# Output projection of the first prompt tile in pieces within the last decode steps, its norm first in the mixing stage, five page slots

## The edit

The first prompt tile's attention output is split into halves (`o_first_halves`) by ScalarE and VectorE in decode step 28. Its output projection, 16 pieces of three matmuls, goes to banks 2 and 3 within `decode`: one piece behind the values of the last item but one, two ahead of the last values, two behind them, two behind the last latent transposes, and nine behind the multiplication by `w_a_uv`. The transposes and scores of decode change banks for it. `mix` begins with that tile's norm, the sample tile comes second, and the tile's own projection and split are gone from it. A page slot is given up for the memory of the halves.

```diff
--- before.py
+++ after.py
@@ -1094,7 +1094,8 @@
 DPAIRS = DEC_BATCH // 2
 ITEMS = DPAIRS * STEPS
 FILLS = DPAIRS * NG
-SLOTS = 6
+SLOTS = 5
+O_SPLIT = 28
 LATENTS = [(0, 0), (0, 1), (1, 0), (1, 1)]
 
 
@@ -1151,6 +1152,7 @@
             return ctx.enter_context(nc.sbuf_tensor(name, shape, dt))
 
         c_st = sb("c_stage", [P, SLOTS - 2, 2, 4, KV_LORA])
+        o0 = sb("o_first_halves", [P, 2, KD, P], F32R)
         m.slot += [c_st[:, i, :, :, :] for i in range(SLOTS - 2)]
         m.r_slot.append(sb("r_stage", [P, 4, 4 * ROPE])[:, :, :])
         ct = sb("c_t", [P, 2, 2, KC, 4 * P])
@@ -1176,11 +1178,11 @@
         pt_ps, pt_ok, pv = s("d_pt_psum"), s("d_pt_ok"), s("d_pv")
         ld_ok, o_ok, li_ok, on_ok = s("ld_ok"), s("o_ok"), s("li_ok"), s("on_ok")
         fo_ps, fo_ok = s("fo_psum"), s("fo_ok")
-        uv = s("uv_psum")
+        uv, o0_hi, o0_lo = s("uv_psum"), s("o0_hi_ok"), s("o0_lo_ok")
 
         block = ctx.enter_context(nc.Block())
-        TB = (0, 1, 2, 7)
-        SB, PB, VB = (3, 4), 5, 6
+        TB = (0, 2, 3, 7)
+        SB, PB, VB = (1, 4), 5, 6
 
         @block.sync
         def _(sp):
@@ -1295,6 +1297,22 @@
                     last = nc.tensor.transpose(ps[:, PB, k * P:(k + 1) * P], on[:, k * P:(k + 1) * P], m.ident[:, :])
                 last.then_inc(fo_ps, 1)
 
+            def out_first(first, end):
+
+                if first == 0:
+                    by_act, by_dve = ct_taken(FILLS, 0)
+                    pe.wait_ge(tr_a, by_act)
+                    pe.wait_ge(tr_d, by_dve)
+                    pe.wait_ge(wo_hi, KD)
+                    pe.wait_ge(wo_lo, KD)
+                    pe.wait_ge(o0_hi, 1)
+                    pe.wait_ge(o0_lo, 1)
+                for i in range(first, end):
+                    half, k, c = i // KD, i % KD, slice(512 * (i // KD), 512 * (i // KD) + 512)
+                    nc.tensor.matmul(ps[:, 2 + half, :], o0[:, 0, k, :], m.wo_hi[:, k, c], start=k == 0, stop=False)
+                    nc.tensor.matmul(ps[:, 2 + half, :], o0[:, 0, k, :], m.wo_lo[:, k, c], start=False, stop=False)
+                    nc.tensor.matmul(ps[:, 2 + half, :], o0[:, 1, k, :], m.wo_hi[:, k, c], start=False, stop=k == KD - 1)
+
             scores(0)
             tiles(1)
             for n in range(ITEMS):
@@ -1304,21 +1322,25 @@
                 transposes(n)
                 if n + 1 < ITEMS:
                     scores(n + 1)
+                else:
+                    out_first(1, 3)
                 values(n)
+                if n == ITEMS - 2:
+                    out_first(0, 1)
                 if step == 0 and q:
                     latent_out(q - 1)
+            out_first(3, 5)
             latent_out(DPAIRS - 1)
+            out_first(5, 7)
 
             pe.wait_ge(c_in[FILLS % SLOTS], 128 * (FILLS // SLOTS) + 16)
             pe.wait_ge(fo_ok, 2 * DPAIRS)
-            by_act, by_dve = ct_taken(DPAIRS * NG, 0)
-            pe.wait_ge(tr_a, by_act)
-            pe.wait_ge(tr_d, by_dve)
             for p in range(PAIRS):
                 for k in range(KC):
                     last = nc.tensor.matmul(ps[:, 0, p * 64:(p + 1) * 64], wuv[:, k, p * P:(p + 1) * P],
                                             olt[:, k, 2 * p:2 * p + 2, :].rearrange("p h t -> p (h t)"), start=k == 0, stop=k == KC - 1)
             last.then_inc(uv, 1)
+            out_first(7, 2 * KD)
 
         @block.scalar
         def _(act):
@@ -1357,6 +1379,8 @@
                     tiles(n + 2)
                 if n + 1 < ITEMS:
                     exp(n + 1)
+                if n == O_SPLIT:
+                    copy(o0[:, 0, :, :], m.ot[:, :, 0:P]).then_inc(o0_hi, 1)
             act.wait_ge(uv, 1)
             copy(m.ot[0:V_HEAD, :, SEQ:TOK], ps[0:V_HEAD, 0, :].rearrange("p (h c) -> p h c", h=PAIRS)[:, :, 0:N_SAMPLE])
             copy(m.ot[V_HEAD:P, :, SEQ:TOK], ps[V_HEAD:P, 0, :].rearrange("p (h c) -> p h c", h=PAIRS)[:, :, N_SAMPLE:64])
@@ -1454,6 +1478,9 @@
                     row_max(n + 1)
                     denominators(n + 1)
                 update(n)
+                if n == O_SPLIT:
+                    dve.wait_ge(o0_hi, 1)
+                    nc.vector.tensor_tensor(o0[:, 1, :, :], m.ot[:, :, 0:P], f32(o0[:, 0, :, :]), ALU.subtract).then_inc(o0_lo, 1)
                 if step == STEPS - 1:
                     normalise(q)
                 if step == 0 and q:
@@ -1461,7 +1488,7 @@
             latent_out(DPAIRS - 1)
 
 
-MIX = [TT - 1] + list(range(TT - 1))
+MIX = [0, TT - 1] + list(range(1, TT - 1))
 
 
 def mix(nc, io, m, sem):
@@ -1519,15 +1546,14 @@
                 for k in range(KD):
                     for w in (whi, wlo):
                         for g in range(4):
-                            mm = nc.tensor.matmul(ps[32 * g:32 * g + 32, bank(0), 0:256], m.ot[:, k, cols(0)],
+                            mm = nc.tensor.matmul(ps[32 * g:32 * g + 32, bank(1), 0:256], m.ot[:, k, cols(1)],
                                                   f32(w[:, k, 256 * g:256 * g + 256]), start=k == 0 and w is whi, stop=k == KD - 1 and w is wlo)
                 mm.then_inc(mm_ps, 1)
 
             def out_proj(i):
-                pe.wait_ge(o_hi, i)
-                pe.wait_ge(o_lo, i)
-                if i >= 2:
-                    pe.wait_ge(z_ok, i - 1)
+                pe.wait_ge(o_hi, i - 1)
+                pe.wait_ge(o_lo, i - 1)
+                pe.wait_ge(z_ok, i - 1)
                 for half in range(2):
                     c = slice(512 * half, 512 * half + 512)
                     for k in range(KD):
@@ -1564,7 +1590,6 @@
                 last.then_inc(m.up, 1)
 
             out_samples()
-            out_proj(1)
             for i in range(TT - 2):
                 out_proj(i + 2)
                 transposes(i)
@@ -1587,15 +1612,15 @@
             def split_o(i):
                 nc.scalar.activation(m.athi[:, :, cols(i)], m.ot[:, :, cols(i)], ACT.Copy).then_inc(o_hi, 1)
 
-            for i in range(1, 3):
-                split_o(i)
-            act.wait_ge(mm_ps, 1)
-            for g in range(4):
-                last = nc.scalar.activation(zs[:, 256 * g:256 * g + 256], ps[32 * g:32 * g + 32, bank(0), 0:256], ACT.Copy)
-            last.then_inc(zs_ok, 1)
+            split_o(2)
             for i in range(TT):
                 if i + 3 < TT:
                     split_o(i + 3)
+                if i == 1:
+                    act.wait_ge(mm_ps, 1)
+                    for g in range(4):
+                        last = nc.scalar.activation(zs[:, 256 * g:256 * g + 256], ps[32 * g:32 * g + 32, bank(1), 0:256], ACT.Copy)
+                    last.then_inc(zs_ok, 1)
                 act.wait_ge(var_ok, i + 1)
                 nc.scalar.activation(std[0:rows(MIX[i]), :], var[0:rows(MIX[i]), :], ACT.Sqrt).then_inc(std_ok, 1)
                 if i == 2:
@@ -1620,7 +1645,7 @@
                 return nc.vector.tensor_tensor(out, src, f32(hi), ALU.subtract)
 
             def split_o(i):
-                dve.wait_ge(o_hi, i)
+                dve.wait_ge(o_hi, i - 1)
                 lo(m.atlo[:, :, cols(i)], m.ot[:, :, cols(i)], m.athi[:, :, cols(i)]).then_inc(o_lo, 1)
 
             def x1_t(i):
@@ -1631,17 +1656,17 @@
                     k4 = slice(4 * half, 4 * half + 4)
                     lo(m.atlo[:, k4, cols(i)], src, m.athi[:, k4, cols(i)]).then_inc(t_lo, 1)
 
-            for i in range(1, 3):
-                split_o(i)
+            split_o(2)
             for i in range(TT):
                 r, zi = rows(MIX[i]), z[0:rows(MIX[i]), i % 3, :]
                 if i + 3 < TT:
                     split_o(i + 3)
-                if i == 0:
+                if i == 1:
                     dve.wait_ge(zs_ok, 1)
                     mixed = zs[:, :]
                 else:
-                    dve.wait_ge(mm_ps, i + 1)
+                    if i:
+                        dve.wait_ge(mm_ps, i)
                     mixed = ps[:, bank(i):bank(i) + 2, :].rearrange("p a c -> p (a c)")
                 dve.wait_ge(x_in[i % 3], 16 * (i // 3 + 1))
                 nc.vector.scalar_tensor_tensor(out=zi, in0=zi, scalar=ALPHA, in1=mixed, op0=ALU.mult, op1=ALU.add).then_inc(z_ok, 1)
```

## The program it belongs to

```python
def mla_attend_sample(...):
    past_c = cache_kv_latent[page_table].reshape(b, -1, KV_LORA)
    ...
    p = softmax(concatenate([sc_past, sc_new], -1))
    o_lat = einsum('bhqk,bkc->bqhc', p[..., :n_past], past_c) + einsum('bhqk,bkc->bqhc', p[..., n_past:], c_kv)
    return einsum('bqhc,chd->bqhd', o_lat, w_a_uv)

def trunk(...):
    o = attend(q_nope, q_rope, c_kv, k_r)
    mix = o.reshape(b, t, N_HEADS * V_HEAD) @ w['w_a_out']
    x = layer_norm(DEEPNORM_ALPHA * x + mix, w['ln_g'][i, 0], w['ln_b'][i, 0])
    f, fs = conv_ffn(x, ffn_prev[i], w['w_f_up'][i], w['w_f_conv'][i], w['b_f_conv'][i], w['w_f_down'][i])
```

## The kernel as it stood

| | us |
|---|---|
| median of 3 runs (lowest, highest) | 1646.36 (1644.57, 1647.68) |
| the profiled execution, its own time | 1645.75 |
| its span in the trace | 1643.9 |
| TensorE matmul busy | 1597.9 (97% of the span) |
| VectorE busy | 936.4 (57%) |
| ScalarE busy | 585.6 (36%) |
| GpSimd busy | 194.5 (12%) |

### Profiler output for the unedited kernel

The page is one execution under the profiler, slowest core; times in us unless marked ns, Lnnn a source line. Parts: engine busy times, 40 slices in busy tenths (PEclk is TensorE's granted clock), DMA queues, the critical chain, the costliest instruction groups (busy, mean ns, idle before and its releaser), DMA issues. The chain is left out here.

```text
span 1643.9 us, 29599 instructions
## 1 busy us (share of the span) xinstructions
PE 1597.9 (97%) x10341; PEld 1412.4 (86%) x10341; DVE 936.4 (57%) x1813; ACT 585.6 (36%) x1280; POOL 194.5 (12%) x305
## 2 busy tenths in 40 slices
PE   7989999999999999999999999999999999999997
PEld 6988888888886556657879999999999999999995
DVE  4665666656665565544765555655545554455556
ACT  4455655555653333322223131221312213131145
POOL 1000000000000420000003021120211202112001
PEclk9999999999999999998999999999999999999999
DMA  6111111011114765522104010211102112020003
GB/s 205 57 29 31 28 24 24 12 28 26 32 43 143 226 211 164 174 80 93 39 26 141 27 55 22 64 53 35 52 26 64 40 37 64 26 64 25 27 27 116
DMA packets 151135, 109.18 MB, mean 66 GB/s; under 512 B 54791, under 2 KB 139973, under 8 KB 150904
## 3 DMA queue, kind: packets, MB, share of 16 engines
q1 hardware_dynamic: 148488, 101.76, 21.2%
q0 software_dynamic: 1968, 5.59, 1.1%
q10 hardware_dynamic: 576, 0.52, 0.1%
HBM read 101.88 MB, written 10.14 MB: 68 GB/s over the span
## 5 line engine op out<-in xcount | busy, mean ns | idle before, releaser
L1864 PE MATMUL banks<-act_hi,up_hi 128*128 128x352 f32 (+2 forms) x1040 | 336.9, 324 | 3.1 <-PEq L1470 2.9
L1865 PE MATMUL banks<-act_lo,up_hi 128*128 128x352 f32 (+2 forms) x1040 | 336.3, 323 | 0.0
L1866 PE MATMUL banks<-act_hi,up_lo 128*128 128x352 f32 (+2 forms) x1040 | 336.0, 323 | 0.0
L1864 PEld LDWEIGHTS banks<-act_hi,up_hi 128*128 128x128 f32 x1040 | 196.5, 189 | 3.6 <-issue 3.1
L1865 PEld LDWEIGHTS banks<-act_lo,up_hi 128*128 128x128 f32 x1040 | 196.3, 189 | 0.0
L1866 PEld LDWEIGHTS banks<-act_hi,up_lo 128*128 128x128 f32 x1040 | 196.2, 189 | 0.0
L2157 DVE TENSOR_TENSOR o_t<-o_t,banks 128x352 f32<-128x352 f32 x240 | 120.9, 520 | 94.5 <-PE banks L1866 94.2
L2136 DVE SCALAR_TENSOR_TENSOR conv_out<-conv_in,conv_now,conv_out 128x1072 f32<-128x1072 f32 x42 | 64.6, 1537 | 185.9 <-ACT conv_out L2011 185.9
L1018 DVE TENSOR_REDUCE neg_max<-banks 128x1 f32<-128x896 f32 (+7 forms) x128 | 96.7, 755 | 116.8 <-PE banks L804 116.3
L2002 ACT ACTIVATE conv_in<-banks 128x352 f32<-128x352 f32 x84 | 36.2, 457 | 336.2 <-PE banks L1866 336.2
L1864 PE MATMUL banks<-gated_hi,down_hi 128*128 128x352 f32 x480 | 155.8, 325 | 0.0
(11 more groups left out here) (330 smaller groups left out, 3099.4 us busy)
## 6 DMA issues: line engine op xcount, KB each, us to landing
weight_stage<-in_w_f_up SPq DMA_DIRECT2D x44, 512.0 KB, 4.6
c_stage<-in_cache_kv_latent SPq DMA_DIRECT2D x156, 128.0 KB, 2.2
down_stage<-in_w_f_down SPq DMA_DIRECT2D x22, 512.0 KB, 4.2
head_weights_stage<-in_cache_kv_latent SPq DMA_DIRECT2D x48, 128.0 KB, 2.2
rope_query_tab<-in_cache_kv_latent SPq DMA_DIRECT2D x48, 128.0 KB, 2.2
o_t<-in_x_prompt SPq DMA_DIRECT2D x8, 512.0 KB, 3.8
rope_rows<-in_cache_k_rope SPq DMA_DIRECT2D x256, 16.0 KB, 2.0
wo_stage<-in_w_a_out POOLq DMA_DIRECT2D x8, 512.0 KB, 4.6
```

What stands on the lines that cost most here:

```text
L1864: nc.tensor.matmul(o, ws[0], xs[0], start=first, stop=False)
L1865: nc.tensor.matmul(o, ws[0], xs[1], start=False, stop=False)
L1866: return nc.tensor.matmul(o, ws[1], xs[0], start=False, stop=last)
```

## Forecast, written ahead of the run

TensorE was taken to set the time where the change acts. Filled idle time 3.2 us plus clock 2.2 minus costs 0.5 gave 4.9 us less, 1641.5 us; the range was 1638.0 to 1645.5 us.

## Measured

Run time stayed within half a per cent, down by 0.48%.

| | before | after |
|---|---|---|
| median of 6 runs each, us | 1644.48 | 1635.82 |
| lowest, highest | 1640.67, 1647.68 | 1635.36, 1639.39 |
| ratio after/before | | 0.9952, 95% interval 0.994 to 0.9964 |
| the profiled execution, us | 1645.75 | 1635.36 |
| its span in the trace | 1643.9 | 1633.5 |

The ratio is 7.9 us less, between 5.9 and 9.9. The forecast was 4.9 us less and a time between 1638.0 and 1645.5; the direction was right, and the gain was larger.

What follows compares the result with a forecast made beforehand.

Steps and rivals of the forecast that it cites:

- The idle time of 3.2 us: Last decode item: moved matmuls fill 2.45 us of three TensorE gaps and about 0.8 of 1.10 us at the boundary.
- The clock, counted as 2.2 of at most 4.5 us: End of decode and sample projection: filled gaps may hold the granted clock; up to 4.5 us lost, 2.2 counted.
- 0.5 us for the split in decode and for a wait on the first tile's addition: Decode step 28 and mix: two split operations and a possible wait of the second tile's projection, 0.5 us cost together.
- Five slots cost nothing: Page loads in decode: one slot less should cost nothing, as transfers were issued well ahead.
- The rival that page loads would land too late, 1650 us: Decode: late page loads cost 25 steps 0.15 us each, clock unchanged, 1650 us; slower had a chance of 0.06.
- The order of the norms: Start of mix, first prompt tile normed before the samples: no gain counted.
- The base: Whole kernel before: the starting time from which the gain was subtracted, 1646.36 us, the median of three executions.

## Afterwards

### Why the prediction missed its range

The main cause of the outcome is the removal of idle gaps of TensorE in the last decode item, which counted twice: 2.7 us as idle time, and again because the granted clock no longer fell behind them. In the profiled execution before, the clock stood at its lower level (1.2 instead of 2.4 GHz) through most of the `w_a_uv` multiplication and half of the sample projection. These took 5.98 and 9.16 us; with the gaps filled they took 3.68 and 7.04 us at a granted clock of 1.00, 4.4 us less. The boundary between the stages gave another 0.8 us. The sum, 7.9 us, equals the measured 7.9 us (5.9 to 9.9) by luck, since the clock term is that of one pair of executions.

Point by point:

- *The idle time of 3.2 us.* Right. Three gaps of 0.78, 1.05 and 0.62 us vanished, and the boundary fell from 1.10 to 0.30 us. A fourth gap of 0.26 us went too, which makes 3.5 us. The moved matmuls, 11.3 us in the trace before (753.65 to 764.95), brought nothing beyond what fell into idle time, as forecast.
- *The clock, counted as 2.2 of at most 4.5 us.* This is the step that failed. The prediction reasoned that the up-projection's 64-column matmuls stay and might still take the clock down, and so counted half. They did not: in all four traces in which the gaps before them were filled, the clock was 1.00 through them and through the sample projection, and in all four in which the gaps stood it fell. The term measured 4.4 us in the traces; the time of the whole change, 7.9 us less the 3.5 us of idle time, leaves 4.4 for it too, and at least 2.4 by the interval. With this term at 4.4 the forecast would have been 7.1 us less, 1639.3 us. The evidence by itself is the kernel before with three unused matmul groups of 0.7 us added, one in each gap: it did more work and took 1640.81 us against 1643.92, ratio 0.9983 (0.9973 to 0.9993), with the clock at 1.00. The reverse also held: with all sixteen pieces put behind the `w_a_uv` multiplication, so that the gaps were open and the boundary covered, the clock fell to 0.50 again, and the ratio to before was 0.9981 instead of 0.9952.
- *0.5 us for the split in decode and for a wait on the first tile's addition.* Neither cost anything. The split ran from 691.5 to 693.8 us in the kernel after, and the two steps around it last the same in both traces: 13.35 us from 691.57 to 704.92 before, 13.35 us from 689.54 to 702.89 after, each from values to values. And the addition, although it waited 0.76 us for its load, was done before TensorE wanted its banks.
- *Five slots cost nothing.* Right: the slots and banks alone gave a ratio of 0.9998 (0.9981 to 1.0014). The rival that page loads would land too late, 1650 us, did not come about.
- *The order of the norms.* It was given no gain, and alone it had none that could be measured: 1.0004 (0.9990 to 1.0019).
- *The base.* The prediction subtracted from 1646.36, the median of three executions; six gave 1644.48. That is 1.9 us of the distance between 1641.5 and 1635.82.

What stays open is how much the clock is worth on average over many executions. The traces say 4.4 us. The timed ratios say 2.8 us (1.2 to 4.4) for the three fitted groups, which delayed nothing in their trace (the steps that they stand in last 1.44, 2.99 and 1.07 us, against 1.44, 2.99 and 1.06 before), about 2 us for the gaps opened again, and 4.4 us (2.4 to 6.4) for the change itself. A version with seven unused groups, of which 1.9 us did not fit into the gaps, gave 1.0009 (0.9995 to 1.0023). That leaves only 0.4 us for the clock, at most 2.7, though its trace shows the clock at 1.00 and that section 2.5 us shorter. The traces of both versions with unused groups are of the fastest execution of their set. A low stretch that is shorter in some executions of the kernel before would explain the smaller averages, and mean clocks from 0.989 to 0.995 leave room for it, but the three traces with the same last item as before (the kernel before, slots and banks alone, order alone) all show 10.2 us at the lower clock.

The Trainium skill, page "TensorE: Matmul & The Clock Gate", section "A second HAM failure mode: psum-queue depth-cycling", describes such a case: short idle times between groups of matmuls, frequent enough, make the clock swing between its two levels. By that section, the trace agrees: gaps of 0.26, 0.78, 1.05 and 0.62 us were enough here. The same page's section "Why this matters for your kernels" advises against long idle gaps between bursts of matmuls. Read as if only long gaps mattered, it would have had the decode tail, whose longest gap was 1.05 us, keep the clock, and the trace shows that it fell; the measurement decides.

### What to carry to other kernels

Where the granted clock in a stretch is under 1, look at the idle gaps ahead of it, and not only at the instructions in it: gaps of about a microsecond or less, close together in a tail of dependent steps, can cost more at the lower clock afterwards (4.4 us in this trace) than as idle time (2.7 us). Not every such row of gaps does it: from 555 to 570 us of the kernel before TensorE was busy 4.23, 4.51 and 4.08 of 5 us, and the clock stayed at 1.00. Independent matmuls moved into the gaps are worth both sums; whether the clock is the cause can be tried cheaply with matmuls that nobody reads, sized to the gaps. And take the whole clock term, or none, as two cases of the forecast, each with its chance, since a mean of the two is a time that neither of them gives.

### What was not expected of the hardware

- Adding work made a kernel faster: nine unused matmuls of 512 columns in three gaps, 2.8 us less (1.2 to 4.4).
- In the kernel before the clock was low from about 738.6 us, and the up-projection matmuls kept TensorE busy without a gap to 743.4 us, and still the clock did not return in them; it returned in the sample projection (0.62 in the window from 745 to 750 us of the kernel before).
- GpSimd's subtraction of the output weights stretches tiny VectorE operations. In the kernel before a 128x1 minimum, a link of the chain from scores to exponentials, took 2.42 us while it ran beside a subtraction, and the next exponential began only after it. Timeline of the kernel before:

```profile
586.36 2.41 POOL L1210 TENSOR_TENSOR wo_lo<-wo_stage,wo_hi 128x1024 fp32r<-128x1024 f32 x1
586.37 2.42 DVE L1380 TENSOR_TENSOR neg_run_max<-neg_run_max,neg_new_max 128x1 f32<-128x1 f32 x1
```

In other steps the same operation takes 0.16 us. The kernel after met the overlap as well, but later in the subtraction:

```profile
584.34 2.40 POOL L1212 TENSOR_TENSOR wo_lo<-wo_stage,wo_hi 128x1024 fp32r<-128x1024 f32 x1
584.80 1.95 DVE L1404 TENSOR_TENSOR neg_run_max<-neg_run_max,neg_new_max 128x1 f32<-128x1 f32 x1
```

How the two fall together differs between executions, and that is the likely source of the 2 us between the traces in the first half of decode; it was read from traces, not tried. The Trainium skill, page "GPSIMD Engine Reference", section "Key points", says that GpSimd shares its SBUF interfaces with VectorE and contends with VectorE instructions that have two SBUF inputs. The trace agrees: the stretched operation has two inputs in SBUF and ended with GpSimd's to 0.02 us (588.79 and 588.77).
